# The low part of each weight quarter made on VectorE instead of GpSimd, in a recurrent layer on eight cores

**Profile.** One profiled execution on the slowest core, in us unless ns is written; L12 is line 12 of the kernel. 1 busy time (PEld: TensorE's weight loads), 2 busy tenths in 40 slices (PEclk: granted clock), 3 DMA queues, 4 the chain that ended last, 5 costly groups with the idle time before them and its releaser, 6 DMA issues.

```text
span 1075.6 us, 16120 instructions; the slowest of 8 cores (1048.1 to 1075.6 us)
## 1 busy us (share of the span) xinstructions
PE 962.3 (89%) x6612; PEld 932.4 (87%) x6612; DVE 694.2 (65%) x938; ACT 419.9 (39%) x639; POOL 523.3 (49%) x369
## 2 busy tenths in 40 slices
PE   4889999967999999999999965999699999999991
PEld 4889999957999999999999855999599888989991
DVE  5977186354195392681953979364986777887772
ACT  5710422401422404214224070364464665665650
POOL 3957378346477495594775956000512342422001
PEclk9969999988999999999999998999899999999996
DMA  9512113384122132131221383996159866465645
GB/s 250 176 47 70 59 60 90 67 144 111 60 69 88 41 90 68 55 94 59 69 89 40 79 246 139 116 305 219 67 171 266 243 222 229 177 222 206 206 138 40
DMA packets 45925, 139.43 MB, mean 130 GB/s; under 512 B 4819, under 2 KB 14236, under 8 KB 36508
## 3 DMA queue, kind: packets, MB, share of 16 engines
q1 hardware_dynamic: 35376, 123.79, 37.8%
q0 software_dynamic: 1840, 6.85, 3.7%
q10 hardware_dynamic: 8636, 7.76, 3.5%
HBM read 134.82 MB, written 7.76 MB: 133 GB/s over the span
## 4 chain that ended last, share of the span: by engine, by line
PE 61%; POOL 13%; DVE 10%; DMA 8%; issue 4%; ACT 2%; SPq 0%; ACTq 0%; DVEq 0%; POOLq 0%
PE ps L492 27%; PE ps L526 14%; PE ps L479 8%; PE ps L519 7%; POOL qsp L344 7%; DMA wraw<-in_w_b 4%; DMA raw<-in_w_a 3%; POOL qsp L342 3%; POOL gw L344 2%; DVE wsp L1064 2%; DMA xland<-in_x_t 1%; PE ps L626 1%; PE ps L607 1%; POOL gw L342 1%; PE ps L454 1%
## 5 line engine op out<-in xcount | busy, mean ns | idle before, releaser
L492 PE MATMUL ps<-xh,qsp 128*128 128x342 f32 (+1 forms) x2048 | 396.6, 317 | 52.3 <-POOL qsp L344 30.7
L492 PEld LDWEIGHTS ps<-xh,qsp 128*128 128x128 f32 x2048 | 338.0, 194 | 55.9 <-issue 26.2
L492 PE MATMUL ps<-xl,qsp 128*128 128x342 f32 (+1 forms) x1024 | 239.8, 316 | 0.0
L344 POOL TENSOR_TENSOR qsp<-raw,qsp 128x512 fp32r<-128x512 f32 x128 | 232.3, 1815 | 10.7
L342 POOL TENSOR_SCALAR qsp<-raw 128x512 fp32r<-128x512 f32 x128 | 115.9, 905 | 193.6 <-PE ps L492 156.7
L1064 DVE TENSOR_TENSOR wsp<-wraw,wsp 128x2048 fp32r<-128x2048 f32 x69 | 160.8, 2330 | 57.5 <-ACT wsp L735 57.1
L492 PEld LDWEIGHTS ps<-xl,qsp 128*128 128x128 f32 x1024 | 182.4, 194 | 0.0
L519 PE MATMUL ps<-yh,wsp 128*128 128x258 f32 x768 | 149.6, 293 | 25.1 <-DVE yl L1124 9.7
L735 ACT ACTIVATE wsp<-wraw 128x2048 fp32r<-128x2048 f32 x67 | 128.2, 1914 | 110.4 <-PE ps L526 49.4
L519 PEld LDWEIGHTS ps<-yh,wsp 128*128 128x128 f32 x768 | 125.3, 197 | 28.9 <-DVE yl L1124 12.3
L526 PE MATMUL ps<-xq,wsp 128*128 128x260 f32 x1024 | 133.0, 288 | 0.0
(11 more groups left out here) (181 smaller groups left out, 992.0 us busy)
## 6 DMA issues: line engine op xcount, KB each, us to landing
wraw<-in_w_b SPq DMA_DIRECT2D x72, 1024.0 KB, 6.8
raw<-in_w_a SPq DMA_DIRECT2D x125, 256.0 KB, 3.0
xland<-in_x_t SPq DMA_DIRECT2D x16, 513.0 KB, 15.6
raw<-in_w_ri SPq DMA_DIRECT2D x16, 256.0 KB, 3.2
bias_blk<-bias_row ACTq DMA_DIRECT2D x1, 4096.0 KB, 42.1
biasb<-bias_blk POOLq DMA_DIRECT2D x4, 1024.0 KB, 11.4
x<-in_x_t POOLq DMA_DIRECT2D x1, 2064.0 KB, 32.8
y_t<-gs ACTq DMA_DIRECT2D x14, 129.0 KB, 3.2
```

The costliest lines, as they stand in the source:

```text
L344: pool.tensor_tensor(lo, w, hi.bitcast(F32), ALU.subtract).then_inc(S["w_split"], 1)
L492: op = pe.matmul(ps[:, bank + g, 0:c.stop - c.start], qsp[:, RANK[x] % NQ, wp, k % QK, :], (xh, xl)[xp][:, k, c], start=(k == 0 and n == 0 ...
```

**Old kernel.**

| what | value |
|---|---|
| measured time, median of 3 runs | 1070.78 us (1070.75 to 1071.56) |
| profiled execution, span of its slowest core | 1075.6 us |
| PE busy | 962.3 us, 89% |
| VectorE busy | 694.2 us, 65% |
| GpSimd busy | 523.3 us, 49% |
| GpSimd low part (L344), 128 of the qsp tile | 1815 ns in the mean, 232.3 us |
| GpSimd high part (L342), 128 of the qsp tile | 905 ns in the mean, 115.9 us |
| VectorE waiting for ScalarE in the gate steps (L1020), 60 to 610 us | 153.3 us, 42 times |

**Reference program.**

```python
def rglru_layer(x, conv_prev, h0, g_pre, g_post, w_in, conv_w, conv_b, w_r, b_r, w_i, b_i, lam, w_out):
    xn = rmsnorm(x, g_pre)
    u, gate = jnp.split(xn @ w_in, 2, axis=-1)
    ext = jnp.concatenate([conv_prev.astype(u.dtype), u], axis=1)
    conv = conv_b
    for tap in range(CONV_W):
        conv = conv + ext[:, tap:tap + T] * conv_w[tap]
...
    r = jax.nn.sigmoid(jnp.einsum('btnc,ncd->btnd', ub, w_r).reshape(B, T, LRU_WIDTH) + b_r)
    i = jax.nn.sigmoid(jnp.einsum('btnc,ncd->btnd', ub, w_i).reshape(B, T, LRU_WIDTH) + b_i)
    log_a = -LRU_C * r.astype(jnp.float32) * jax.nn.softplus(-lam.astype(jnp.float32))
    a = jnp.exp(log_a)
    mult = jnp.sqrt(-jnp.expm1(2.0 * log_a))
    bterm = mult * (i * conv).astype(jnp.float32)
    bterm = bterm.at[:, 0].add(a[:, 0] * h0.astype(jnp.float32))
    _, h = lax.associative_scan(lru_combine, (a, bterm), axis=1)
    y = h.astype(x.dtype) * jax.nn.silu(gate)
    out = y @ w_out
    return x + rmsnorm(out, g_post), new_conv, h[:, -1]
```

**Patch.** GpSimd makes only the high part of each quarter (and no longer waits for it). A new function on VectorE, `low_quarters(rank)`, makes all low parts, in the fixed order, up to the quarter of the given rank, waiting for each high part. Calls to it are put between VectorE's own steps: among the x tiles, in the convolution, in the gate steps and in the recurrence. Nothing else is computed differently.

```diff
@@ -65,6 +65,7 @@
 RESULT = [slice(n, n + 4) for n in range(0, KT, 4)]
 RESULT_DVE, RESULT_POOL, RESULT_ORDER = (0, 1, 2), 3, (0, 1, 3, 2)
 Y_PARTS = (slice(0, KT // 2), slice(KT // 2, KT - 2))
+LOW_AT_X = {0: 1, 2: 2, 4: 3, 6: 4, 8: 5, 10: 6, 13: 7}
 PASSES = ((0, 0), (0, 1), (1, 0))
 QG_ORDER = ((0, 0), (0, 1), (1, 0), (0, 2), (1, 1), (0, 3), (1, 2), (1, 3))
 Q_DONE = [4 * QG_ORDER.index((0, g)) + 4 for g in range(4)]
@@ -267,6 +268,14 @@
     QUARTERS = [x for segment in SEGMENTS for x in segment]
     AT = {x: n for n, x in enumerate(QUARTERS)}
     RANK = {x: n for n, x in enumerate(x for x in QUARTERS if x[1] < 4)}
+    BY_RANK = [AT[x] for x in RANK]
+
+    def quarter_parts(n):
+
+        i, tile, _ = QUARTERS[n]
+        if tile < 4:
+            return [qsp[:, RANK[QUARTERS[n]] % NQ, part].rearrange("p k c -> p (k c)") for part in range(2)]
+        return [gw[:, part, tile - 4].rearrange("p k c -> p (k c)") for part in range(2)]
 
     def quarter(n):
 
@@ -334,14 +343,9 @@
                 r = RANK[QUARTERS[n]]
                 if r >= NQ:
                     pool.wait_ge(S["w_used"], r - NQ + 1)
-                hi, lo = (qsp[:, r % NQ, part].rearrange("p k c -> p (k c)") for part in range(2))
-            else:
-                if i:
-                    pool.wait_ge(S["ri_done"], 12 * i)
-                hi, lo = (gw[:, part, tile - 4].rearrange("p k c -> p (k c)") for part in range(2))
-            pool.tensor_scalar(hi, w, 1.0, 1.0, ALU.mult, ALU.mult).then_inc(S["w_hi"], 1)
-            pool.wait_ge(S["w_hi"], n + 1)
-            pool.tensor_tensor(lo, w, hi.bitcast(F32), ALU.subtract).then_inc(S["w_split"], 1)
+            elif i:
+                pool.wait_ge(S["ri_done"], 12 * i)
+            pool.tensor_scalar(quarter_parts(n)[0], w, 1.0, 1.0, ALU.mult, ALU.mult).then_inc(S["w_hi"], 1)
             if n in POOL_ADDS_AFTER:
                 j = POOL_ADDS_AFTER.index(n)
                 pool.wait_ge(S["x_sq"], X_POOL[j] + 1)
@@ -900,6 +904,18 @@
         def mean_eps(out, in_):
             return dve.tensor_scalar(out, in_, 1.0 / D, EPS, ALU.mult, ALU.add)
 
+        split = 0
+
+        def low_quarters(rank):
+
+            nonlocal split
+            end = BY_RANK[min(rank, len(BY_RANK) - 1)] + 1
+            for n in range(split, end):
+                hi, lo = quarter_parts(n)
+                dve.wait_ge(S["w_hi"], n + 1)
+                dve.tensor_tensor(lo, raw[:, n % RAWQ, :], hi.bitcast(F32), ALU.subtract).then_inc(S["w_split"], 1)
+            split = max(split, end)
+
         dve.wait_ge(S["par_in"], 16)
         lam = prm[:, :, R_LAM]
         own.link(dve.tensor_scalar(spt[:, 2, :], lam, -1.0, None, ALU.mult))
@@ -914,6 +930,8 @@
 
         for k in range(KT):
             x_tile(k)
+            if k in LOW_AT_X:
+                low_quarters(LOW_AT_X[k])
             if k in X_DVE:
                 if k > X_DVE[0]:
                     dve.wait_ge(S["x_added"], X_DVE.index(k))
@@ -947,6 +965,7 @@
             own.link(dve.tensor_tensor(spt[:, 3, :], prm[:, :, R_SC + tap], prm[:, :, R_CW + tap], ALU.mult))
             own.link(dve.tensor_tensor(sadd[:], sadd[:], spt[:, 3, :], ALU.add))
         dve.tensor_copy(oc[:, :, 3:5], prm[:, :, R_SC + 1:R_SC + 3]).then_inc(S["setup_done"], 1)
+        low_quarters(9)
         dve.wait_ge(S["bias_mm"], 1)
         dve.tensor_copy(brow, ps[0:NH, RB_, 0:BW]).then_inc(S["bias_sb"], 1)
 
@@ -976,7 +995,7 @@
                 op = dve.tensor_tensor(u[:, 3 + g * TG:3 + (g + 1) * TG], ps[:, 3 * m + g, 0:TG], rstd[:, grp(g)], ALU.mult)
             op.then_inc(S["u_read"], 1)
 
-        def conv(i, m):
+        def conv(i, m, *ranks):
 
             k, v = 2 * i + m, cv[:, m, :]
 
@@ -989,6 +1008,8 @@
             own.link(dve.tensor_scalar(v, u[:, 3:3 + NT], col(R_CW + 3), col(R_CB), ALU.mult, ALU.add))
             own.step(dve.tensor_tensor(v[:, SEQ:SEQ + 1], v[:, SEQ:SEQ + 1], sadd[:, k:k + 1], ALU.add))
             for tap in (2, 1, 0):
+                if len(ranks) > 2 - tap:
+                    low_quarters(ranks[2 - tap])
                 op = dve.scalar_tensor_tensor(out=v[:, 0:SEQ], in0=u[:, tap:tap + SEQ], scalar=col(R_CW + tap), in1=v[:, 0:SEQ],
                                               op0=ALU.mult, op1=ALU.add)
                 if tap:
@@ -1021,6 +1042,8 @@
                     .then_inc(S["i_read"], 1)
                 if s == 1:
                     conv_lo(i, 2)
+                if i < BLOCKS - 1:
+                    low_quarters(RANK[i + 1, 0, NQ - 1] + (-3, -1, 0, 2, 3, 3)[s])
                 if s == 3:
                     evac_g(i, 1)
                 if s == 4:
@@ -1032,12 +1055,13 @@
             dve.wait_ge(S["act_step"], 12 * i + 12)
             dve.tensor_scalar(h[:, :, :], h[:, :, :], TINY, None, ALU.max).then_inc(S["w_ready"], 1)
 
-        def recur(i):
+        def recur(i, *ranks):
 
             dve.wait_ge(S["root"], i + 1)
             own.link(dve.scalar_tensor_tensor(out=h[:, :, :], in0=rc[:, :, :], scalar=1.0, in1=h[:, :, :], op0=ALU.add, op1=ALU.mult))
             dve.wait_ge(S["i_read"], 6 * i + 6)
             own.step(dve.scalar_tensor_tensor(out=cv[:, :, :], in0=cv[:, :, :], scalar=0.5, in1=h[:, :, :], op0=ALU.mult, op1=ALU.mult))
+            low_quarters(ranks[0])
             for m in range(2):
                 firsts = rc[:, m, 0:SEQ].rearrange("p (b c) -> p b c", c=OWN)[:, :, 0]
                 own.step(dve.tensor_tensor(firsts, firsts, keep[:], ALU.mult))
@@ -1051,6 +1075,7 @@
                 dve.tensor_copy(oc[:, k, 6:8], h[:, m, SEQ - 1:SEQ + 1]).then_inc(S["oc_ready"], 1)
                 dve.scalar_tensor_tensor(out=gs[:, m, :], in0=h[:, m, T0:NT], scalar=0.5, in1=gs[:, m, :], op0=ALU.mult, op1=ALU.mult)\
                     .then_inc(S["y_ready"], 1)
+                low_quarters(ranks[m])
 
         def y_low(n):
 
@@ -1065,18 +1090,38 @@
 
         for i in range(BLOCKS):
             last = i == BLOCKS - 1
-            evac_u(i, 0)
-            if i:
-                recur(i - 1)
-            conv(i, 0)
-            if 0 < i < BLOCKS - 1:
+            r = RANK[i, 0, NQ - 1]
+            if i == 0:
+                evac_u(i, 0)
+                low_quarters(11)
+                conv(i, 0, 12)
+                evac_u(i, 1)
                 evac_g(i, 0)
                 silu(i, 0)
-            evac_u(i, 1)
-            if i == 0:
+                conv(i, 1, 14, 15)
+            elif not last:
+                low_quarters(r + 3)
+                evac_u(i, 0)
+                low_quarters(r + 4)
+                recur(i - 1, r + 5, r + 6)
+                conv(i, 0, r + 7, r + 8)
+                low_quarters(r + 10)
                 evac_g(i, 0)
                 silu(i, 0)
-            conv(i, 1)
+                low_quarters(r + 11)
+                evac_u(i, 1)
+                low_quarters(r + 12)
+                conv(i, 1)
+            else:
+                low_quarters(r + 3)
+                evac_u(i, 0)
+                low_quarters(r + 4)
+                recur(i - 1, r + 5, r + 6)
+                conv(i, 0, r + 7)
+                low_quarters(r + 8)
+                evac_u(i, 1)
+                conv(i, 1, r + 9, r + 10, r + 11)
+                low_quarters(r + 12)
             conv_lo(i, 0)
             conv_lo(i, 1)
             if last:
@@ -1085,7 +1130,7 @@
             input_gates(i)
         y_low(1)
         low(1)
-        recur(BLOCKS - 1)
+        recur(BLOCKS - 1, 0, 0)
         dve.wait_ge(S["stage_hi"], 3)
         dve.tensor_tensor(yl[:, KT - 2:KT, :], gs[:], yh[:, KT - 2:KT, :].bitcast(F32), ALU.subtract).then_inc(S["stage_lo"], 1)
         dve.wait_ge(S["stage_lo"], 3)
```

**Forecast.** The prediction took TensorE to bound the recurrent layer, with only its idle rest to win: 4 us at the start, 8 in steady blocks, 4 at the late blocks' end, together about 16 us, giving 1055 us, range 1044 to 1067.

**After the run.** The kernel now needs 1.2% more time.

The kernel with the change took 1084.33 us (median of 5 runs) against 1071.54 us for the kernel before in the same runs: ratio 1.012, interval 1.0089 to 1.0151. The forecast was 1055 us, range 1044 to 1067. A few runs of either kernel were disturbed (up to 1129.91 us); the ratios leave those out. The profiled execution has a span of 1082.5 us on its slowest core, core 4; in the profile of before it was core 0.

A forecast was written before the change was run, and what follows sets the result against it.

The forecast's parts named there:

- VectorE and GpSimd hold each other up, and the move takes that away: VectorE and GpSimd slow each other; moving the low parts gives back about 0.65 us per quarter where both engines work.
- The idle time of steady blocks is won, 8 us in about five blocks: Recurrent layer's steady blocks: TensorE idles 2.2 us in 70; most is won in about five blocks, 8 us.
- The subtractions stand right behind the TensorE work that frees their slot, so few come late: Low-part subtractions follow the PE work freeing their slot, ahead of use, so few should come late; no time given.
- Start, 4 us won: Start: about 9 quarters save 6 us on the x-tile chain, minus 2 us VectorE waits for a late high part.
- Late end, 4 us won: Late blocks' end: PE idles 8.6 us in 40 behind narrow quarters GpSimd splits at nearly 4 us each; 4 us won.
- The long transfer's stall stays: The long stall near 217 to 254 us belongs to a transfer and stays.
- The other side: Twelve unrelieved 0.6 us subtractions add 7 us between wide tile and gates; gates 2 us late, seven blocks: 1085 us.

**Why the prediction was wrong.**

The prediction said 1055 us, faster with 0.87. The kernel took 1084.33 us against 1071.54 us, a ratio of 1.012.

**The main cause.** VectorE works in order, and the change put into its stream waits for parts that GpSimd can make only after VectorE's own earlier subtractions have freed a raw buffer. In a steady block four subtractions stand ahead of the gate evacuation; in the block read here, on the slowest core, the last waited 2.80 us for a weight load that the first had released. The SiLU step of the gate, after which TensorE may use the gate's PSUM bank for the next block, came at 327.37 us instead of about 324; TensorE stood for 4.17 us (2.20 before), and then ran at a granted clock of 0.50 (1.2 GHz): 66 matmuls took 12.85 us, 10.21 or 11.74 before. With one raw buffer more and every VectorE step left in place, the gap fell to 1.08 us, the clock stayed at 1.00, each of the fourth, fifth and sixth of the eight blocks took 69.4 to 69.5 us in place of 72.7 to 74.1, and the kernel took 0.9934 of the time before (0.9887 to 0.9981). The same buffer added to the kernel before gained nothing in those blocks and lost 0.6% over all, so the gain is the end of that wait and not deeper prefetch.

By the Trainium skill, "PSUM — Partial Sum Buffer", Engine vs sequencer instructions, the queues of ScalarE, VectorE and GpSimd are strict FIFO. The trace agrees: the gate evacuation, free to run at 320.04 us, stands behind the 2.80 us wait.

Step by step:

- *VectorE and GpSimd hold each other up, and the move takes that away.* Right. The convolution step fell from 1750 to 1359 ns, and 128 subtractions of 0.74 us (forecast 0.6) raised VectorE's busy time by only 12.9 us. The Trainium skill, "SBUF — State Buffer", SBUF: two separate sides, calls the port pair that the two share an exclusive lock: a VectorE operation with two SBUF inputs and a GpSimd operation that reads SBUF do not share it, and whichever starts first has it for the whole instruction. The trace fits: one VectorE subtraction, 0.69 us alone, took 2.90 us beside a GpSimd addition.
- *The idle time of steady blocks is won, 8 us in about five blocks.* This failed, though the gain was there to be had: with the fourth buffer the fourth to sixth blocks took 208.5 us together in place of 213.4 us before the change, 1.6 us a block, as forecast. As built they took 220.4 us, 2.3 us a block more.
- *The subtractions stand right behind the TensorE work that frees their slot, so few come late.* This is the step that failed. It looked at the four split buffers, which TensorE frees, and not at the three raw buffers, which VectorE now frees itself in order. Between 60 and 610 us VectorE waited 33.9 us in 17 waits for high parts of the wide and narrow quarters.
- *Start, 4 us won.* About 3 us were won and then lost. TensorE finished the matmuls of its first gate tile at 90.6 us instead of 93.6 (median of the cores). It was not by shorter waits for x tiles: apart from the first wait of 12 to 14 us, which stayed, they were 2 to 6 us before and 6 to 7 after; what went is a wait of 2 to 3 us for the sums of squares. Then VectorE waited 3.17 us ahead of the first convolution, TensorE stood 4.9 us where it had stood 1.4, with a granted clock of 0.50 over the next 3.2 us, and the first block's gate steps ended at 140.0 us instead of 137.0. With those subtractions put between the taps of the convolution the gap was 2.5 us and the end 135.75 us. That end varies by some us between executions, so the gaps are the firmer evidence.
- *Late end, 4 us won.* In the last block two TensorE waits of 2.0 and 2.1 us became one of 0.5 us (slowest core of each kernel), 3.6 us won. But a gap of 3.90 us came in just ahead of that block. There VectorE waited 4.42 us for the high part of a quarter for the gates r and i, which GpSimd may write only when TensorE has done the last gate product of the block, and the SiLU step stood behind it. So the last block gained 2.2 us and the one before it lost 3.2. The fourth buffer does not help here: the gap stayed, 4.31 us, and that block took 72.2 us as in the kernel before (72.1). An order that takes this wait away was not tried.
- *The long transfer's stall stays.* It grew: 83.2 us to 86.1 us in the block in which a transfer of 4 MB runs. A fourth buffer made it longer still, with either kernel (87.9 and 87.4). Why a deeper queue of loads costs there was not tried; the cause stays open.
- *The other side: no relief for twelve subtractions, high parts late, gates some 2 us late in seven blocks, 1085 us.* The time was close to this. Half of its reason came true: high parts came late and the gate step in a steady block came some 3 us late. The other half did not, as the relief paid for the subtractions. It also left out what a gap costs beyond its length: with five extra VectorE operations ahead of the gate step in the kernel before, the gaps were 6.5 us, 4.3 us longer than before, and cost 4.4 to 6.8 us in each of the fourth to sixth blocks.

Even with the fourth buffer the gain over the kernel before was 0.66%, about 7 us of the 16 forecast.

**What two attempts at a better order showed.** With the gate evacuation and SiLU step alone moved ahead of the subtractions the kernel took 1.0128 of the time before: the same VectorE wait now delayed the convolution, and TensorE stood 2.9 to 3.6 us at the gate products. With two of the subtractions also put behind the evacuation of the second wide tile it was 1.0056, with gaps of 1.6 to 3.9 us there. The wait has to go; moving it only chooses who stands behind it.

**What to carry to other kernels.**

When a producer's step is moved to another engine, the release of its input buffer moves too: follow every ring through the new engine's program order, the loads included, and look for a step that waits for a transfer which the same engine released just before. An engine with idle time and short operations is no safe host if the step to be put in waits for others and a step that frees a bank for TensorE stands behind it. A gap on TensorE can cost more than its length: behind the one of 4.17 us the same 66 matmuls took up to 2.6 us longer.

**What the runs showed of the hardware.**

The same gap can leave the clock up or bring it down. In the kernel before, a gap of 2.20 us was followed by a granted clock of 1.00 in some blocks and by 0.57 to 0.61 over the next 4 us in others, 10.21 or 11.74 us for the same 66 matmuls, which is why steady blocks before took either 70.6 or 72.1 us. With the change, gaps of 3.90, 4.17 and 4.88 us were each followed by 0.50 (the 1.2 GHz level) over the next 3.2 us; with the fourth buffer a gap of 1.08 us was followed by 1.00. Against the kernel before, the change with the fourth buffer saved 1.1 us in a block of 70.6 us, which is what its gap is shorter, and 2.6 us in a block of 72.1 us, where the clock had been lost too.

A mutual hold-up of two engines can hide most of a move's price: 93.5 us of new VectorE operations raised its busy time by 12.9 us.
